# First expert's down weights fetched during the mixing's end; the experts' list by rank made ahead of the capacities

**Profiler page.** The page is one execution under the profiler, slowest core; times in us unless marked ns, Lnnn a source line. Parts: engine busy times, 40 slices in busy tenths (PEclk is TensorE's granted clock), DMA queues, the critical chain, the costliest instruction groups (busy, mean ns, idle before and its releaser), DMA issues. The chain is left out here.

```text
span 1688.2 us, 24201 instructions
## 1 busy us (share of the span) xinstructions
PE 1501.6 (89%) x9986; PEld 721.6 (43%) x9986; DVE 523.0 (31%) x1125; ACT 251.8 (15%) x515; POOL 134.4 (8%) x124
## 2 busy tenths in 40 slices
PE   5998889788889799899988999899998997989975
PEld 1785365577764544234322433234322432334321
DVE  0323896844446763110211111111011111102104
ACT  1322456423221100000000000000000000000000
POOL 1351000011100010000000000000000000000003
PEclk9998989679979789999989999999999998999986
DMA  8991311400025459999999899999999899999987
GB/s 335 387 312 38 138 68 44 194 3 3 3 78 208 139 195 399 408 414 411 408 412 411 356 363 404 409 409 407 411 414 405 368 407 406 415 412 369 419 347 280
DMA packets 101430, 506.87 MB, mean 300 GB/s; under 512 B 13752, under 2 KB 25573, under 8 KB 49669
## 3 DMA queue, kind: packets, MB, share of 16 engines
q1 hardware_dynamic: 83078, 470.66, 69.8%
q0 software_dynamic: 5392, 18.48, 3.1%
q10 hardware_dynamic: 12848, 16.16, 2.8%
HBM read 471.44 MB, written 33.82 MB: 299 GB/s over the span
## 5 line engine op out<-in xcount | busy, mean ns | idle before, releaser
L1835 PE MATMUL ps_big<-w_gu_raw,xT_big 128*64 128x512 f32 x832 | 190.8, 602 | 13.7 <-DMA w_gu_raw<-w_gu_dram 13.0
L1830 PE MATMUL ps_big<-w_gu_raw,xT_big 128*128 128x512 f32 x448 | 198.8, 601 | 1.2 <-ACT xT_big L2050 1.2
L1841 PE MATMUL ps_small<-w_gu_raw,xT_small 128*32 128x512 f32 x960 | 120.3, 629 | 21.3 <-DMA w_gu_raw<-w_gu_dram 21.1
L1830 PEld LDWEIGHTS ps_big<-w_gu_raw,xT_big 128*128 128x128 f32 x448 | 84.3, 192 | 105.5 <-issue 99.7
L1860 PE MATMUL ps_y<-w_out_sb,hT_big 128*64 128x512 f32 x416 | 102.9, 630 | 10.3 <-DMA w_out_sb<-w_dn_dram 9.8
L1835 PEld LDWEIGHTS ps_big<-w_gu_raw,xT_big 128*64 128x64 f32 x832 | 55.5, 137 | 131.6 <-issue 93.7
L1853 PE MATMUL ps_y<-w_out_sb,hT_big 128*128 128x512 f32 x224 | 99.8, 598 | 0.8 <-DMA w_out_sb<-w_dn_dram 0.8
L2103 DVE COPY hT_small<-ps_small 128x256 f32<-128x256 f32 (+1 forms) x19 | 9.1, 481 | 283.9 <-PE ps_small L1825 283.9
L2022 ACT ACTIVATE cat_tm<-cat_tm 128x512 f32<-128x512 f32 (+1 forms) x20 | 15.6, 780 | 537.4 <-DVE cat_tm L2111 537.4
L1847 PE MATMUL ps_y<-w_out_sb,hT_small 128*32 128x256 f32 x960 | 65.3, 420 | 15.7 <-DMA w_out_sb<-w_dn_dram 15.7
L2126 DVE TENSOR_SCALAR cat_tm<-ps_small 128x256 f32<-128x256 f32 (+1 forms) x19 | 9.1, 481 | 225.7 <-PE ps_small L1841 160.0
(11 more groups left out here) (432 smaller groups left out, 2025.7 us busy)
## 6 DMA issues: line engine op xcount, KB each, us to landing
w_gu_raw<-w_gu_dram SPq DMA_DIRECT2D x256, 1024.0 KB, 19.0
w_out_sb<-w_dn_dram SPq DMA_DIRECT2D x128, 1024.0 KB, 21.5
w_out_sb<-w_ada_dram SPq DMA_DIRECT2D x16, 1024.0 KB, 7.5
y_dram<-zero_rows SPq DMA_DIRECT2D x58, 256.0 KB, 6.6
w_out_sb<-w_ada_dram SPq DMA_DIRECT2D x16, 512.0 KB, 10.9
w_in_sb<-w_in_dram ACTq DMA_DIRECT2D x5, 1024.0 KB, 10.9
w_out_sb<-w_out_dram SPq DMA_DIRECT2D x1, 4096.0 KB, 13.4
y_dram<-modb ACTq DMA_DIRECT2D x7, 512.0 KB, 7.7
```

The lines of the kernel that those rows point to most:

```text
L1830: last = pe.matmul(ps[:, q, :], xT[:, n, :], wg[n][:, q * 512:(q + 1) * 512], start=False, stop=(n == NG - 1))
L1835: last = pe.matmul(ps[HB * (q % 2):HB * (q % 2) + HB, q // 2, :], xT[:, n, 0:HB], wg[n][:, q * 512:(q + 1) * 512], start=False, stop=(n == ...
L1841: last = pe.matmul(ps[32 * q:32 * q + 32, 0, :], xT[:, n, 0:32], wg[n][:, q * 512:(q + 1) * 512], start=False, stop=(n == NG - 1))
```

**Starting point.**

| what | value |
|---|---|
| time, median of 3 | 1686.29 us |
| the profiled execution's own time | 1690.04 us |
| its span | 1688.2 us |
| mean granted TensorE clock | 0.925 |
| PE busy | 1501.6 us, 89% of the span |
| VectorE busy | 523.0 us, 31% |
| HBM read and written | 471.44 MB and 33.82 MB, 299 GB/s over the span |
| queue of SyncE (q1) | 470.66 MB, 69.8% of the 16 DMA engines' span |
| TensorE idle for `w_gu` pieces, 32-row blocks (L1841) | 21.1 us |
| TensorE idle for `w_dn` pieces, 32-row blocks (L1847) | 15.7 us |

**Computes.**

```python
mix = jnp.concatenate([o_rwkv, o_dsa], axis=-1) @ w_out[l]
x = _layernorm(alpha * x + (1.0 + gt1) * mix, ln1_g[l], ln1_b[l])
u = x * (1.0 + sc2) + sh2
...
logits = (xt @ w_router + b_router).astype(jnp.float32)
top_val, top_idx = lax.top_k(logits, TOP_K_EXPERTS)
gates = jax.nn.softmax(top_val, axis=-1)
...
def expert_block(args):
    e, tok = args
    xb = xt[tok]
    gu = xb @ w_gu[e] + b_gu[e]          # w_gu[e] is 1024 x 2048: 8 MB
    gate = jnp.minimum(gu[:, 0::2], SWIGLU_LIMIT)
    up = jnp.clip(gu[:, 1::2], -SWIGLU_LIMIT, SWIGLU_LIMIT)
    h = (up + 1.0) * (gate * jax.nn.sigmoid(gate * SWIGLU_ALPHA))
    return h @ w_dn[e] + b_dn[e]         # w_dn[e] is 1024 x 1024: 4 MB
```

**Patch.** In `route` the down pieces 2 and 3 of expert 0 are issued once TensorE has used the upper half of `w_out` for the last time, ahead of the third store of normed rows; pieces 0 and 1 once the whole mixing is done, ahead of the fourth store. In `experts` the list of experts by rank is made from the ranks alone, by a matmul between the third and fourth bias matmul, and SyncE starts from it; the list of extra blocks is made later, by a second matmul behind the first gate piece. VectorE waits for that one further on. The copy of the first block's turned tokens is made in two halves, and the first four gate pieces need only the first half.

```diff
+            def first_down(n):
+                sp.dma_start(wd[:, n, :, :], io["w_dn"][0, 0].rearrange("(c p a) n -> p c a n", p=P, a=2)[:, n, :, :]).then_inc(sh.w_dn_in[n], 16)
+
             for i in range(NT):
+                if i == 2:
+                    sp.wait_ge(upper_used, 1)
+                    first_down(2)
+                    first_down(3)
+                if i == 3:
+                    sp.wait_ge(mix_done, NT)
+                    first_down(0)
+                    first_down(1)
                 sp.wait_ge(u2_ready, i + 1)
                 sp.dma_start(sh.u2_dram[i * P:(i + 1) * P, :], u2[:, i % 2, :]).then_inc(u2_stored[i % 2], 16)
...
-            for n in range(KC // 2):
-                sp.dma_start(wd[:, n, :, :], io["w_dn"][0, 0].rearrange("(c p a) n -> p c a n", p=P, a=2)[:, n, :, :]).then_inc(sh.w_dn_in[n], 16)
...
-            attended(3, 1)
+            attended(3, 1).then_inc(upper_used, 1)
...
-            sp.wait_ge(expert_ready, 2)
+            sp.wait_ge(expert_ready, 1)
...
                 for q in range(4):
                     pe.matmul(ps_b[:, q, :], sh.const("ones")[0:1, :], sh.bias_raw[0:1, q * 512:(q + 1) * 512], start=True, stop=False)
+                    if q == 2:
+                        pe.wait_ge(picks_ready, 1)
+                        pe.matmul(ps_y[0:1, 0, 0:N_EXP], sh.const("own")[0:N_EXP, 0:1], sh.chooses[0:N_EXP, 0:N_EXP], start=True, stop=True).then_inc(at_done, 1)
                 pe.wait_ge(xb_in, 16)
                 for c in range(KC):
                     last = pe.transpose(xT_first_ps[:, c, :], x_b[:, c * P:(c + 1) * P], ident)
+                    if c == KC // 2 - 1:
+                        last.then_inc(half_first, 1)
                 last.then_inc(xb_turned, 1)
-                pe.wait_ge(xb_ready, 1)
+                pe.wait_ge(first_ready, 1)
                 for n in range(NG):
+                    if n == NG // 2:
+                        pe.wait_ge(xb_ready, 1)
                     pe.wait_ge(g_in[n], 16)
                     last = gate_full(ps_b, xT_b, n)
...
                     if n == 0:
-                        pe.wait_ge(picks_ready, 1)
-                        pe.matmul(ps_y[0:1, 0, 0:BLOCKS], sh.const("own")[0:N_EXP, 0:1], sh.chooses[0:N_EXP, :], start=True, stop=True).then_inc(at_done, 1)
+                        pe.wait_ge(picks_ready, 2)
+                        pe.matmul(ps_y[0:1, 0, N_EXP:BLOCKS], sh.const("own")[0:N_EXP, 0:1], sh.chooses[0:N_EXP, N_EXP:BLOCKS], start=True, stop=True).then_inc(at_done, 1)
...
+            act.wait_ge(half_first, 1)
+            act.copy(xT_b[:, 0:KC // 2, :], xT_first_ps[:, 0:KC // 2, :]).then_inc(first_ready, 1)
             act.wait_ge(xb_turned, 1)
-            act.copy(xT_b[:, :, :], xT_first_ps).then_inc(xb_ready, 1)
+            act.copy(xT_b[:, KC // 2:KC, :], xT_first_ps[:, KC // 2:KC, :]).then_inc(xb_ready, 1)
...
             rt(v.tensor_reduce(rank, beats, AX.X, ALU.add))
-            v.tensor_copy(triple[:, 0, :], rank)
+            rt(v.tensor_tensor(turned_rows[:, 0, :], rank, sh.const("picks"), ALU.mult))
+            rt(v.tensor_reduce(own_rows[:, 0:1], turned_rows[:, 0, :], AX.X, ALU.add))
+            v.tensor_scalar(sh.chooses[:, 0:N_EXP], sh.const("blocks")[:, 0:N_EXP], own_rows[:, 0:1], None, ALU.is_equal).then_inc(picks_ready, 1)
...
             rt(v.tensor_scalar(cap, cap, 192.0, None, ALU.add))
+            v.wait_ge(at_done, 1)
+            v.tensor_copy(sh.expert_at[:, 0:N_EXP], ps_y[0:1, 0, 0:N_EXP]).then_inc(expert_ready, 1)
...
-            v.wait_ge(at_done, 1)
-            v.tensor_copy(sh.expert_at[:, 0:BLOCKS], ps_y[0:1, 0, 0:BLOCKS]).then_inc(expert_ready, 1)
-
+            later_lists = lambda: v.tensor_copy(sh.expert_at[:, N_EXP:BLOCKS], ps_y[0:1, 0, N_EXP:BLOCKS]).then_inc(expert_ready, 1)
...
             rt(v.tensor_tensor(product, picked, along(pos.rearrange("p a b -> p (a b)"), TOP_E, 1), ALU.mult))
             every = sh.rows[:, :, :].rearrange("p k a -> p (k a)")
+            v.wait_ge(at_done, 2)
+            later_lists()
```

More of the change, by code:

```diff
@@ L1318, in route @@
                                                                      sem("exact_ready"))
+        upper_used = sem("w_out_upper_used")
         block = e(nc.Block())
@@ L1362, in attended @@
                 for j in range(HALF, KC):
-                    pe.matmul(accumulator(i, q), catT[:, j, i * P:(i + 1) * P], sh.w_out[:, j, q * 512:(q + 1) * 512], start=(j == HALF), stop=False)
+                    last = pe.matmul(accumulator(i, q), catT[:, j, i * P:(i + 1) * P], sh.w_out[:, j, q * 512:(q + 1) * 512], start=(j == HALF), stop=False)
+                return last
             def gate(i):
@@ L1649, in experts @@
         fence_zero, fenced = sem("fence_zero"), sem("fenced")
+        half_first, first_ready = sem("first_half_turned"), sem("first_half_ready")
         NR = NT * TOP_E
@@ L1694, in extra_count @@
         def extra_count(eng):
-            eng.wait_ge(expert_ready, 2)
+            eng.wait_ge(expert_ready, 3)
             return eng.value_load(sh.expert_at[0:1, BLOCKS:BLOCKS + 1], min_val=0, max_val=EXTRA)
@@ L2190, in _ @@
             rt(v.tensor_tensor(first, upto, extra, ALU.subtract))
-            rt(v.tensor_tensor(turned_rows[:, :, :], triple[:, :, :], along(sh.const("picks"), 3, 1), ALU.mult))
-            rt(v.tensor_reduce(own_rows[:, :], turned_rows[:, :, :], AX.X, ALU.add))
-            v.tensor_scalar(sh.chooses[:, 0:N_EXP], sh.const("blocks")[:, 0:N_EXP], own_rows[:, 0:1], None, ALU.is_equal)
+            rt(v.tensor_tensor(turned_rows[:, 1:3, :], triple[:, 1:3, :], along(sh.const("picks"), 2, 1), ALU.mult))
+            rt(v.tensor_reduce(own_rows[:, 1:3], turned_rows[:, 1:3, :], AX.X, ALU.add))
             rt(v.tensor_scalar(sh.chooses[:, N_EXP:BLOCKS], sh.const("blocks")[:, 0:EXTRA], own_rows[:, 1:2], None, ALU.is_ge))
```

**Forecast.** The prediction took the end to follow TensorE's pass through the first expert's gate pieces, which starts the weight stream. Terms of 3.8, about 2 and 0 to 2 us, likeliest 6.5 off 1686.3, gave 1680.0 us, range 1674.5 to 1685.0.

**Outcome.** The edit hardly moved the run time (-0.24%).

The changed kernel takes 1683.43 us (median of 22 executions, 1679.06 to 1688.52), the kernel before 1688.13 us (median of 22, 1680.61 to 1694.68). The ratio is 0.9976 with a 95% interval of 0.9966 to 0.9986: 4.1 us faster, with an interval of 2.4 to 5.7 us (the two medians themselves lie 4.70 us apart). The profiled execution of after took 1683.81 us, with a mean granted clock of 0.932.

A forecast was written before the change was run, and what follows sets the result against it.

The forecast's parts named there:

- nothing later takes the gain back: Stream of expert weights to the end: DMA engines always busy from 700 us, one buffer per piece, so the lead should last.
- the earlier list alone gives little: Experts' start: list was ready at 608.7 us, but the first buffer was free only at 608.25.
- first term: Start of first gate piece: gather's wait 2.6 plus halved copy 1.5 less list's matmul 0.2, about 3.8 us sooner.
- second term: TensorE's pauses for the hot matrices: they shrink as VectorE does some 2.5 us of work beforehand, about 2 us.
- third term: Granted clock around the first gate piece: may rise sooner with TensorE's idle gap closed, open, worth 0 to 2 us.
- feared way to a slower time: Early down pieces hold up fourth store of normed rows and biases; first expert starts about 2 us later, giving 1689 us.

**Why the kernel became faster, and by less than forecast.**

Starts are counted here from the first bias matmul of the experts' stage in the same trace. There are six traces: of the two kernels, and of four variants that are told below by what was changed in them. Each variant was profiled once. "Piece 0" is the first of the first expert's eight gate pieces.

**The main cause.** Before the change, the first expert's down weights (4 MB, issued from 7.4 us ahead of the first bias matmul on) were still flowing while the first expert's tokens were gathered. The gather took 9.0 us to land and TensorE idled 2.56 us for it. With the down weights fetched during the mixing's end it landed after 5.5 us and that idle time was gone. With this part alone moved, TensorE began turning the tokens 7.09 us after its first bias matmul instead of 9.72, and the kernel took 1684.73 us against 1687.55 (in these runs); with this part alone put back, the other two parts left in, TensorE idled 2.57 us for the gather again, which took 9.5 us, and the kernel took 1685.57 us, against 1683.43 for the whole change. Over the six traces the gather took 9.0 and 9.5 us beside the down weights and 5.3 to 6.1 us without them. That is 2.6 of the 4.4 us which the traces show. The Trainium skill, "DMA: Bandwidth & Descriptors", section "Issuing engines are not separate DMA queues", says that transfers started by different engines run on the same DMA engines and interleave; the trace agrees, with a gather issued by GpSimd that takes 9.0 us beside the down pieces issued by SyncE and 5.5 us without them. No run here tells whether the gather was held up in the DMA engines or in the memory behind them.

**That nothing later takes the gain back** was right. The forecast read it from DMA engines that are busy all the time and from one buffer per piece of weights. In all six traces the second expert's first down piece was issued 29.00 us after the last four gate pieces of the first expert began, and the stream took 925 to 927 us from there to a set of down pieces near its end. With the bias matmuls made three times, those gate pieces began 13.67 us later than in the changed kernel and the kernel took 13.73 us more. The DMA engines are not full from the first transfer on, though. Windows of the changed kernel:

```profile
600.00:610.00 10.00, 10.00 (x23) 4.03 (x23) 5.46 (x18) 0.70 (x1) 0.00 (x0) 0.88 0.33 119
...
620.00:640.00 20.00, 19.44 (x89) 7.79 (x88) 14.03 (x15) 1.06 (x1) 6.27 (x3) 1.00 0.88 309
```

Their share is 0.33 in 600 to 610 us, 0.88 in 620 to 640 and 1.01 only in 640 to 660. Until then TensorE, busy in 10.00 us of the first window and in 19.44 us of the second, sets the pace by freeing the buffers.

**That the earlier list alone gives little** was right too. With the list made as before and the other two parts in place, the first transfer of the second expert was issued 1.5 us after the end of piece 0 instead of 0.2 us, and the 29.00 us did not change.

**The first term, 3.8 us for an earlier first gate piece**, came out at 3.43 us (from 12.85 to 9.42 us after the first bias matmul). The gather's wait gave 2.6 as forecast and the copy in halves 1.3 where 1.5 was forecast; it could give little more than TensorE's idle time of 1.16 us for that copy, since all the turns come ahead of the gate pieces in TensorE's order. The list's matmul, moved between the bias matmuls, cost 0.48 us and not 0.2; its own row shows 0.26 of that.

**The second term was mis-sized.** The forecast took 2 us off TensorE's pauses for the hot matrices (the rows of the remaining tokens, multiplied behind gate pieces 2 and 3), since VectorE no longer waits 11.23 us for the list. It took the length of 2.79 us of the first such pause to be mostly waiting, with about 1 us of matmuls. The second pause of the kernel before, where everything was ready, shows what the matmuls themselves take:

```profile
617.97 3.66 PE L1830 MATMUL ps_big<-w_gu_raw,xT_big 128*128 128x512 f32 x8
621.47 1.89 PE L1967 MATMUL ps_y<-sig_small,hT_big 128*128 128x54 f32 x16
623.19 13.96 PE L1830 MATMUL ps_big<-w_gu_raw,xT_big 128*128 128x512 f32 x32
```

From the start of these matmuls to the next gate piece it is 1.72 us. In the first pause it was 2.63 us before (615.34 to 617.97) and 1.73 us after the change. So only 2.63 - 1.73 = 0.9 us was waiting, and this is all that the earlier list gave; with its cost of 0.48 us, 0.4 to 0.5 us is left. The second pause, a row that was at hand, would have given the right size. VectorE's long wait was off the critical path for the rest: in its place there are two waits, of 0.60 and 4.41 us, and TensorE gained 0.9 us by it.

**The third term, up to 2 us from an earlier clock,** came to nothing in the changed kernel. The forecast supposed that closing TensorE's idle gap might raise the granted clock sooner. The first gate piece took 5.56 us against 5.59. Over all six traces it took 4.42 and 5.59 us where TensorE had idled for the gather, and 4.23, 5.15, 5.56 and 5.58 us where it had not, so that gap does not order them. What makes the clock rise sooner in one execution than in another stays open; it moved the start of the last four gate pieces by up to 1.4 us, so a single trace of the changed kernel could as well have shown a gain here, by luck.

The sum by the traces is 3.4 + 0.9 + 0 = 4.3 us; the last four gate pieces start 4.41 us sooner, and the timed difference is 4.1 us (2.4 to 5.7). The forecast difference was 6.3 us, its likeliest sum 6.5, which is some 2 us too much, mostly by the second and third term. The time of 1683.43 us lies in the range that was given, 3.4 us above the value that was named. Of these, 1.8 us come from the starting point and not from a term: the forecast counted from 1686.29 us, the median of three executions, and the median of 22 is 1688.13.

The feared way to a slower time, that the early transfers hold up the stores of normed rows, did not come: from the first store of normed rows to the first bias matmul it was 44.53 us in both traces.

**What to carry to other kernels.**

When a stage streams weights at the full rate of the DMA engines to its end, and has one buffer per piece, its time is set by when TensorE gets through the first pieces and frees their buffers; look for what delays that, and price a fix in the few microseconds there, for here they arrived at the end undiminished (13.67 us of added delay made the kernel 13.73 us longer). Issuing the first transfer alone 1.3 us sooner gave nothing. A small gather whose result starts a stage should not run beside bulk transfers whose data is needed later; move the bulk into a stretch in which the DMA engines stand idle. Before counting a pause as a wait, find the same group of instructions where nothing holds it up, and take its length there as the part that stays.

**What the runs showed of the hardware.**

With the bias matmuls made three times, the granted clock stayed at 0.50 (1.2 GHz) through 21 us of bias matmuls that TensorE ran without a gap and through the turns of the tokens behind them, and rose to 1.00 (2.4 GHz) only within the first gate piece, about 4 us after its start. The bias matmuls read a single row (1x128 against 1x512); the gate pieces read all 128 rows. In all six traces the rise fell 1.3 to 4.1 us behind the start of the first gate piece, by an estimate from its length (twice its excess over the 3.56 us that it takes at a clock of 1.00), never in the bias matmuls or the turns. The Trainium skill, "TensorE: Matmul & The Clock Gate", section "What's actually happening", says that the slow clock is the default and that activity of the engine releases it; the trace agrees in that the clock rose while TensorE was at work, but the 21 us of bias matmuls show that being busy without a gap was not enough here. Whether it is the single row that makes the difference was not tried apart.

The start of the experts' stage moves by several us between single executions: the first bias matmul began at 588.31 us with only the down pieces moved and at 593.93 with the copy in halves added, two kernels whose code ahead of that point is the same. A gain of 4 us is read from one trace only if it is counted from a point behind that scatter.
